# A transformer step with a product-key expert layer: all of u before all of v, and one token tile by indexed fetches

### Which function is being tuned?

```python
idx, gate = top 16 of 256 candidate pairs per head, 8 heads      # 128 of 16384 experts a token
act = gelu(einsum('td,tkd->tk', xblk, expert_u[iblk])) * gblk
out = einsum('tk,tkd->td', act, expert_v[iblk])
```

### What was edited?

- The dense product covers only the 512 prompt tokens in its second half: `TD = 512`, four token tiles, so `y_block` has eight groups (`YG`) instead of ten. z is still computed for all 640 tokens.
- All 128 z tiles run first, then all 32 y blocks. Eight output groups fit in the eight banks, so y is summed in the banks over all blocks (`first`, `last`), and DVE adds the banks to `X` once, at the end. All gelu tiles go through `g_dram`; of each only the 512 columns are loaded back, with a ring of four.
- The gate loop has four passes (`ND`) of 16 z tiles (`ZPT`); a batch follows tiles 4 to 11 of each. Then come 40 tiles (`MID`) and a tail of 12, in which the first eight tiles of v are prepared.
- The last 128 tokens: DVE selects their experts as before (fifth selection), then computes the row numbers of v (`vrow`) and the offsets of the gelu values in `g_dram` (`goff`). In the y stage GpSimd begins 128 indexed fetches of single values (`gather_gelu`, one float for each of 128 tokens) and 128 of rows (`gather_row`, 128 rows of 4 KB, ring of eight). DVE multiplies values and gates (`pick_acts`, eight at a time) and adds each weighted row to `X` (`add_pick`).
- GpSimd takes over all low parts of u and of v, the latter between the fetches. DVE has neither u nor v any more.
- SP's order is written anew for this.

The core of the diff:

```diff
-NTG = T // TG
+TD = SEQ
+ND = TD // P
+NTG = TD // TG
+YG = 2 * ND
-AHEAD = 20
-NA = AHEAD * EB
-TAIL = 2 * EB
-LEAD = NA - 12 * NT - TAIL
+NA = NK
+LEAD = 12
+ZPT = 16
+TAIL = 12
+MID = NK - LEAD - ND * ZPT - TAIL
+VG = 8
...
-            def y_block(par, B, first=False):
+            def y_block(par, B, first=False, last=False):
                 pe.wait_ge(a_sp, B * EB + EB)
                 pe.wait_ge(v_sp, B * EB + EB)
-                for g in range(2 * NT):
-                    if not (first and g < 4):
-                        pe.wait_ge(y_ev, B * (2 * NT) + (g - 3))
+                for g in range(YG):
                     t, half = g // 2, g % 2
-                    bank = 4 + (par * 2 * NT + g) % 4
+                    bank = (4 + g) % 8
+                    if first and g >= 4:
+                        pe.wait_ge(z_ge, NK - 1 if g < 6 else NK)
...
-            with pe.Fori(0, NT) as i:
-                for k in range(12):
-                    z_tile(k % 4, i * 12 + (LEAD + k))
+            with pe.Fori(0, ND) as i:
+                for k in range(ZPT):
+                    z_tile(k % 4, i * ZPT + (LEAD + k))
...
+            y_block(0, 0, first=True)
+            with pe.Fori(0, NBLK // 2 - 1) as i:
                 for s in range(2):
                     y_block(1 - s, i * 2 + (1 + s))
...
+            def feed(par, B):
+                load_gates(par, B)
+                for k in range(EB):
+                    load_v(k, B * EB + k)
                     load_gelu(k, B * EB + k)
...
+            def v_low(k, par, n):
+                pool.wait_ge(v_hi, n + 1)
+                pool.tensor_tensor(v16[:, EB * par + k, 1, :], vst[:, k, :], v16[:, EB * par + k, 0, :],
+                                   ALU.subtract).then_inc(v_sp, 1)
...
+            for k in range(TAIL):
+                if k < 2 * EB:
+                    u_low(k % EB, NK - 2 * EB + k)
+                if 3 <= k < 11:
+                    v_low((k - 3) % EB, (k - 3) // EB, k - 3)
+
+            def gather_gelu(j):
+                pool.indirect_dma_start(gsel[:, j:j + 1], None, g_dram.rearrange("e p (t one) -> (e p t) one", one=1),
+                                        bass.IndirectOffsetOnAxis(ap=goff[:, j:j + 1], axis=0)).then_inc(sp_gel, 16)
+
+            def gather_row(j):
+                pool.indirect_dma_start(vpick[:, j % VG, :], None, v_t.rearrange("e p n -> (e p) n"),
+                                        bass.IndirectOffsetOnAxis(ap=vrow[:, j:j + 1], axis=0))\
+                    .then_inc(sp_row[j % VG], 16)
+
+            pool.wait_ge(sp_idx, 1)
+            pool.wait_ge(z_mm, NK)
+            for s in range(2):
+                pool.wait_ge(gst[s], 16 * (NK // 2))
+            for j in range(VG):
+                gather_gelu(j)
+            for j in range(VG):
+                gather_row(j)
+            for B in range(2, NBLK):
+                if B % 2 == 0:
+                    pool.wait_ge(sp_act, B // 2)
+                    for m in range(VG):
+                        gather_gelu(VG * (B // 2) + m)
+                for k in range(EB):
+                    v_low(k, B % 2, B * EB + k)
+                    j = EB * B + k
+                    pool.wait_ge(sp_acc, CREDIT + j - VG + 1)
+                    gather_row(j)
...
+            def pick_acts(b):
+                dve.wait_ge(sp_gel, b * (16 * VG) + 16 * VG)
+                dve.wait_ge(sp_acc, b * VG + CREDIT)
+                dve.tensor_tensor(asel, gsel[:, bass.ds(b * VG, VG)], sgs[:, bass.ds(b * VG, VG)], ALU.mult)\
+                   .then_inc(sp_act, 1)
+
+            def add_pick(b, m):
+                dve.wait_ge(sp_act, b + 1)
+                dve.wait_ge(sp_row[m], b * 16 + 16)
+                dve.wait_ge(sp_acc, b * VG + (CREDIT + m))
+                dve.scalar_tensor_tensor(out=X[:, ND, :], in0=vpick[:, m, :], scalar=asel[:, m:m + 1], in1=X[:, ND, :],
+                                         op0=ALU.mult, op1=ALU.add).then_inc(sp_acc, 1)
...
+            with dve.Fori(0, NBLK // 2 - 1) as i:
+                pick_acts(i)
+                for s in range(2):
+                    B = i * 2 + (2 + s)
+                    for k in range(EB):
+                        gate_gelu(k, s, B)
+                        add_pick(i, EB * s + k)
+                        gated_low(k, s, B * EB + k)
+            b = P // VG - 1
+            pick_acts(b)
+            for m in range(VG):
+                add_pick(b, m)
+            for g in range(YG):
                 t, half = g // 2, g % 2
+                dve.wait_ge(y_mm, (NBLK - 1) * YG + (g + 1))
                 c = slice(half * 512, half * 512 + 512)
+                dve.tensor_tensor(X[:, t, c], X[:, t, c], PS[:, (4 + g) % 8, :], ALU.add).then_inc(y_ev, 1)
```

More of the change, by code:

```diff
@@ L243, in peer_stream_step @@
         gst = [sem(f"gelu_stored{i}") for i in range(2)]
-        g_in = [sem(f"gelu_loaded{i}") for i in range(2)]
+        g_in = [sem(f"gelu_loaded{i}") for i in range(4)]
         wg_mm = sem("gate_mm_done")
@@ L262, in peer_stream_step @@
         y_ev = sem("y_added")
+        sp_idx = sem("pick_rows_ready")
+        sp_gel = sem("pick_gelu_gathered")
+        sp_act = sem("pick_act_ready")
+        sp_row = [sem(f"pick_row_gathered{i}") for i in range(VG)]
+        sp_acc = sem("pick_added")
         groups = {}
@@ L721, in y_block @@
                             mm = pe.matmul(PS[:, bank, :], a16[:, s, a, t * P:(t + 1) * P],
-                                           v16[:, s, b, half * 512:(half + 1) * 512], start=(e == 0 and x == 0),
-                                           stop=(e == EB - 1 and x == 2))
+                                           v16[:, s, b, half * 512:(half + 1) * 512], start=(first and e == 0 and x == 0),
+                                           stop=(last and e == EB - 1 and x == 2))
                     mm.then_inc(y_mm, 1)
@@ L834, in _ @@
                 sp.sem_inc(wst_s[s], CREDIT)
[L835 to L844, removed]
@@ new lines, in feed @@
+            def feed(par, B):
+                load_gates(par, B)
+                for k in range(EB):
+                    load_v(k, B * EB + k)
+                    load_gelu(k, B * EB + k)
+            with sp.Fori(0, NBLK // 2 - 1) as i:
+                for s in range(2):
+                    feed(s, i * 2 + (2 + s))
+            sp.wait_ge(sp_acc, CREDIT + P)
+            sp.dma_start(y_out[TD:T, :], X[:, ND, :]).then_inc(y_s, 16)
+            for t in range(ND):
+                sp.wait_ge(y_ev, 2 * (t + 1))
@@ L1296, in _ @@
                                .then_inc(wst_s[(j // 2) % 2], 16)
+            n0 = NK - TAIL - MID
+            for k in range(2 * EB):
+                z_out(k, n0 + k, 8 * n0 + 16 * (k // 2))
+            act.wait_ge(tk_exp_in, NT)
+            act.activation(sg, sg, ACT.Exp).then_inc(tk_exp, 1)
+            n0 += 2 * EB
+            with act.Fori(0, MID // EB - 2) as i:
+                for k in range(EB):
+                    z_out(k, i * EB + (n0 + k), i * (8 * EB) + (8 * n0 + 16 * (k // 2)))
             def y_steps(par, B, early=False):
@@ new lines, in _ @@
+            dve.sem_inc(sp_acc, CREDIT)
+            for n in range(2 * EB):
+                k, B = n % EB, n // EB
+                gate_gelu(k, B, B)
+                gated_low(k, B, n)
+            with dve.Fori(0, NBLK // 2 - 1) as i:
+                pick_acts(i)
+                for s in range(2):
+                    B = i * 2 + (2 + s)
+                    for k in range(EB):
+                        gate_gelu(k, s, B)
+                        add_pick(i, EB * s + k)
+                        gated_low(k, s, B * EB + k)
```

247 lines of the change are left out of this document (90 added, 157 removed).

### What does the profiler show before the change?

The page is one execution under the profiler, slowest core; times in us unless marked ns, Lnnn a source line. Parts: engine busy times, 40 slices in busy tenths (PEclk is TensorE's granted clock), DMA queues, the critical chain, the costliest instruction groups (busy, mean ns, idle before and its releaser), DMA issues.

```text
span 2693.0 us, 40543 instructions
## 1 busy us (share of the span) xinstructions
PE 2510.6 (93%) x15847; PEld 1495.3 (56%) x15847; DVE 1592.5 (59%) x2785; ACT 1045.5 (39%) x1340; POOL 401.1 (15%) x209
## 2 busy tenths in 40 slices
PE   6987668997989799999999999999999999999999
PEld 3443544445557577667667644444445665565564
DVE  5143467474459958888887266666665444444443
ACT  5345523444332346567566522222222222223120
POOL 3323122220221232232222200000000000000000
PEclk9998668999989899999999999999999999999999
DMA  4423146325110246566566755454454223223210
GB/s 150 133 78 110 47 162 226 124 90 188 65 64 31 72 133 196 161 205 189 162 196 188 266 191 197 164 199 183 168 198 154 98 90 140 87 99 120 102 40 39
DMA packets 180589, 370.74 MB, mean 138 GB/s; under 512 B 10801, under 2 KB 92738, under 8 KB 172290
## 3 DMA queue, kind: packets, MB, share of 16 engines
q1 hardware_dynamic: 88946, 278.02, 29.4%
q10 hardware_dynamic: 82240, 41.94, 5.4%
q0 software_dynamic: 9296, 49.29, 5.0%
HBM read 292.28 MB, written 76.68 MB: 137 GB/s over the span
## 4 chain that ended last, share of the span: by engine, by line
PE 67%; issue 18%; POOL 5%; DVE 4%; ACT 3%; DMA 2%; SPq 0%; POOLq 0%; DVEq 0%; ACTq 0%
PE banks L721 31%; PE banks L705 16%; PE banks L337 13%; POOL arena L999 4%; PE banks L679 2%; DMA arena<-mv_c 1%; POOL arena L907 1%; ACT arena L1058 1%; PE banks L733 1%; DMA arena<-x_in 1%; PE banks L536 1%; PE banks L328 1%; PE banks L454 0%; PE banks L629 0%; DVE arena L1547 0%
## 5 line engine op out<-in xcount | busy, mean ns | idle before, releaser
L705 PE MATMUL banks<-arena 128*128 128x320 f16 x6144 | 857.9, 302 | 21.9 <-issue 18.4
L721 PE MATMUL banks<-arena 128*128 128x512 f16 x3840 | 833.9, 380 | 4.1 <-DVE arena L1775 4.1
L705 PEld LDWEIGHTS banks<-arena 128*128 128x128 f16 x6144 | 605.1, 99 | 262.7 <-issue 22.6
L721 PEld LDWEIGHTS banks<-arena 128*128 128x128 f16 x3840 | 376.3, 98 | 457.5 <-DVE arena L1775 4.8
L337 PE MATMUL banks<-arena 128*128 128x512 f16 x1632 | 366.1, 387 | 18.6 <-POOL arena L907 11.8
L1775 DVE TENSOR_TENSOR arena<-arena,banks 128x512 f32<-128x512 f32 x320 | 217.4, 685 | 259.1 <-PE banks L721 258.6
L337 PEld LDWEIGHTS banks<-arena 128*128 128x128 f16 x1632 | 161.9, 100 | 218.5 <-issue 22.7
L1244 ACT ACTIVATE arena<-arena 128x1024 f16<-128x1024 f32 x128 | 133.7, 1045 | 350.3 <-PE banks L721 350.3
L999 POOL TENSOR_TENSOR arena<-arena 128x1024 f16<-128x1024 f32 x84 | 192.4, 2293 | 517.9 <-ACT arena L1271 469.4
L1247 ACT ACTIVATE arena<-banks 128x640 f32<-128x640 f32 x128 | 90.1, 704 | 420.3 <-PE banks L705 420.3
L907 POOL TENSOR_TENSOR arena<-arena 128x2048 f16<-128x2048 f32 x40 | 162.8, 4075 | 391.4 <-ACT arena L1015 391.2
(11 more groups left out here) (212 smaller groups left out, 2080.2 us busy)
## 6 DMA issues: line engine op xcount, KB each, us to landing
arena<-u_t SPq DMA_DIRECT2D x128, 512.0 KB, 3.9
arena<-v_t SPq DMA_DIRECT2D x128, 512.0 KB, 4.6
w_dram<-arena ACTq DMA_DIRECT2D x20, 2048.0 KB, 11.8
arena<-w_dram SPq DMA_DIRECT2D x32, 1280.0 KB, 5.5
g_dram<-arena SPq DMA_DIRECT2D x80, 320.0 KB, 2.4
arena<-g_dram SPq DMA_DIRECT2D x80, 320.0 KB, 6.3
arena<-w_in SPq DMA_DIRECT2D x12, 1024.0 KB, 5.2
arena<-bias_p POOLq DMA_DIRECT2D x32, 256.0 KB, 3.1
```

The costliest lines, as they stand in the source:

```text
L705: mm = pe.matmul(PS[:, 2 * (k % 2) + i, 0:320], u16[:, k % 4, a, kk, :], b[:, kk, 320 * i:320 * i + 320], start=(kk == 0 and x == 0), stop ...
L721: mm = pe.matmul(PS[:, bank, :], a16[:, s, a, t * P:(t + 1) * P], v16[:, s, b, half * 512:(half + 1) * 512], start=(e == 0 and x == 0), st ...
```

### How fast was the old version?

| | |
|---|---|
| median of three runs | 2689.08 us (2686.07 to 2694.71) |
| profiled execution | 2694.8 us |
| its span, first to last instruction | 2693.0 us |
| mean granted TensorE clock | 0.959 of full speed |
| PE busy | 2510.6 us, 93% |
| DVE busy | 1592.5 us, 59% |
| ACT busy | 1045.5 us, 39% |
| POOL busy | 401.1 us, 15% |
| DMA traffic | 370.74 MB |

### What was expected?

PE was taken to bound the kernel, without pause in y and with gaps before it. 2693.0 - 165.8 - 14.6 - 28.1 - 4.2 + 7 = 2487.3 us of span, adjusted to 2486 us; range 2466 to 2640.

### Faster or slower?

The kernel now needs 6.8% less time.

| | before | after |
|---|---|---|
| median | 2691.47 us (4 runs, 2686.07 to 2694.71) | 2506.02 us (4 runs, 2502.05 to 2510.79) |
| ratio | | 0.9318, 95% interval 0.9304 to 0.9333 |
| profiled execution, span | 2694.8, 2693.0 us | 2507.68, 2505.9 us |
| POOL busy | 401.1 us | 1070.9 us |
| DMA traffic | 370.74 MB | 444.47 MB |

The change makes the kernel 185 us faster, 6.8%. The forecast was 2486 us with a range of 2466 to 2640: the time is inside, the direction right, and 20 us of the gain are missing. The stretches of the changed kernel answer to the earlier trace rows (length, then busy us and count of PE, PEld, which is TensorE's weight loading, DVE, ACT and POOL, then clock, DMA share, GB/s); the z stage ends and y begins at 1809.56 us.

A forecast was written before the change was run, and what follows sets the result against it.

The forecast's parts named there:

- theory A: In y, GpSimd's work stays hidden under PE's pair of blocks; 2468 to 2505 us by itself, chance 0.60.
- rival B: In y, GpSimd sets the pace as a queue, POOL over 90% busy; 2588 us at 1.8 us a fetch, chance 0.22.
- Steps 1 and 2: On PE, two of ten output groups per y block go, 165.8 us less; the fifth gate pass goes, 14.6 us less.
- Step 3: Gate loop: passes of 16 z tiles instead of 12 end PE's waits for DVE's selection, 28.1 us less.
- Step 4: y sums stay in the banks, so PE's wait for DVE's additions at the start of y goes, 4.2 us less.
- Step 5: All gelu tiles go through memory, 48 more stores beside z tiles; hidden, costing nothing.
- Step 6: GpSimd in y: 37.5 us a pair at 1.2 us a fetch, hidden under PE's 41.4; deciding point 1.44 us a fetch.
- Step 7: Entry into y: PE stalls 4.2 us behind GpSimd's fetches and low parts, then 2.6 us of slower tiles; 7 us more.
- Step 8: DVE in y: delayed by GpSimd's operations to 14.8 of 20.7 us a block, still hidden.
- Step 9: Transfers in y: 6.29 MB a block, 304 GB/s at a share of 0.79 to 0.85, hidden with little to spare.
- Rival D: In y, the transfers bind; 2672 us at 234 GB/s, 2539 us at 280 GB/s, chance 0.10.
- Rival C: In y, fetches and DVE take turns, so a pair sums both engines; 2740 us at 1.2 us a fetch, chance 0.08.

### Why the prediction came out as it did

The direction, the range and where the gain comes from (steps 1 to 4) were right. The point was 20 us low, and one step gives most of that: the forecast theory A, GpSimd hidden under PE's pair, did not hold, by 1.5 us a pair. The time is 1 us above A's own span of 2468 to 2505 and inside the range because the range had room for rival B. Step by step:

- **Steps 1 and 2** (165.8 and 14.6 us): right. The pair has 192 matmuls in 41.6 us, and the gate stretch has four passes.
- **Step 3** (28.1 us): right in its reason, which the passes of 12 tiles show by bringing the waits back, and nearly in size. From 1005.19 to 1809.56 are 804.4 us, with 112 x 6.52 + 32 x 1.79 + 1.3 = 788.8 us of work: 15.6 us of gaps, forecast 14.7. Their make-up differs: the gap at 1383.42 did not come, three waits for ACT's gelu did.
- **Step 4** (4.2 us): the bank wait is gone, and it was worth more. Before, the 2232 matmuls behind it took 484.6 us (1554.80 to 2039.40), where 0.2158 us each give 481.7: 2.9 us of slower work that the step left out. The trace of before shows the clock behind that wait at 0.50 (the columns of the earlier trace rows):

```profile
1554.00:1560.00 6.00, 5.20 (x13) 1.90 (x14) 5.20 (x9) 1.92 (x3) 0.00 (x0) 0.50 0.52 182
```

- **Step 5** (nothing): right in sum; y begins at 1809.56, and by the steps it was to begin at 1810.7.
- **Step 6 failed, and it is the main part of the miss.** It said that "a pair takes GpSimd 18.3 + 16 x 1.2 = 37.5 us, under 41.4: hidden by PE". The price of a fetch was good, 1.16 against 1.2 us, and the low part 2.20 against 2.293. What was left out was between the instructions: 3.1 us of issue gaps and 3.2 us of waits for DVE a pair. In the terms of the deciding point, (42.95 - 8 x 2.20)/16 = 1.58 us a fetch with all that stands beside it, where (41.44 - 17.6)/16 = 1.49 would have been hidden; that is also over the 1.44 us that the prediction named as its own sign of being wrong. The remark that "the wait is short" since a buffer was used eight steps before was the error: the additions run eight rows behind the fetches, so the one that frees the buffer is just the one that stands still beside the low part. The pair passes 41.44 by 1.5 us, times 15 is 22.7 us. So it was rival B, by a hair; the forecast gave it 0.22. B's sign of a busy share over 90% did not come (82 to 86%), since gaps and waits don't count as busy; its other sign, PE waiting for a low part, did.
- **Luck in step 6.** Its two prices were a little high, by 1.4 us a pair together; with them the pair would have come to 43.8 us and the miss would have been larger. And 1.2 us was right for a mixture that the step didn't reckon with: 0.95 us for a fetch by itself and, on average, 0.2 us of standing beside DVE, 3.3 us a pair.
- **Step 7** (a stall of 4.2 us and 2.6 of slower work behind it): 6.64 us measured, and the next 192 matmuls took 43.28 instead of 41.60 us, 1.7 more. Together 8.3 against 7. The stall is longer because the 24 fetches took 31.7 us (1813.58 to 1845.25), 1.32 each with their gaps, where 28.8 were counted. The 1.7 us are within the 22.7 us of the pairs, whose pace GpSimd sets.
- **Step 8**: right that DVE is stretched and stays hidden from PE. It was forecast at 14.8 of 20.7 us a block (71%) and is at 75%. Where it went wrong is that a stretched DVE is not free for GpSimd.
- **Step 9**: 304 GB/s at a share of 0.79 to 0.85 was forecast, 304 at 0.81 measured. Rival D did not happen: with the low parts on DVE the same rate, 302 GB/s, went beside a PE at 100%.

The sum with the measured entries: 22.7 (pairs) + 0.9 (gaps) - 0.2 (entry) - 2.0 (the z stage began its gate loop that much earlier, at 1005.19 against 1007.23) = 21.4 us. The 2.9 us that step 4 left out come off: 18.5 us, against 18.6 us between the spans 2505.9 and 2487.3.

**Rival C**, fetches that take turns with DVE, was given 0.08 and priced at 2740 us as a full sum over both engines. Its mechanism is partly real: a fetch lasts 0.93 us at the least and up to 1.77 us in the change, and up to 2.89 us with the low parts on DVE. But it isn't a sum, because fetches and DVE operations mostly lie beside each other; the pair is 43, not 58 us. The rule of the Trainium skill (SBUF — State Buffer, Who interferes with whom) on two SBUF inputs is borne out for GpSimd's subtraction by the addition's 3.54 against 1.27 us. Whether a fetch is held by the reading of its indexes or by the writing of its descriptors no run here tells.

### What carries over to other kernels?

Price an engine's list with what lies between its instructions: here 36 us of work per pair needed 43 us, and a busy share of 82 to 86% was already the bound. Two engines that exclude each other must be costed together, and a dependence from one back to the other turns the standing still of the one into a wait of the other. Moving 8 operations per pair to the engine that looked busier made both engines less loaded (DVE from 75 to 68, GpSimd from 82 to 58 us of 100), because most of the exclusion went with them; so try the assignment that ends the exclusion before the one that evens out the busy shares.

### What was not expected of the hardware?

- A fetch by index costs GpSimd the same for 128 single floats and for 128 rows of 4 KB (means 1.161 and 1.151 us, least 0.94 and 0.93), with 0.30 us between two fetches, and 0.16 us between a subtraction and a fetch. In a row without DVE beside them, one begins every 1.25 us.
- The same work in another order cost 18 us more. The eight fetches no longer filled the time in which nothing else was allowed, and about half of the loss came from slower matmuls behind the gaps that this left.
- PE's work behind a gap can be slower. Behind the change's gaps of 0.9 to 1.7 us a pair took 41.60 us; the clock from 1900 to 2000 us, with one such gap of 1.66 and one of 0.89, was 1.00. Behind the one of 6.64 us the clock was 0.68 for the next 5 us, and behind one of 2.21 us (at 2116 us) 0.65 for 4 us; behind 8 to 9 us in every pair (values fetched twice) the pair took 43 to 44 us. The length of the gap alone doesn't decide: behind another one of 2.21 us (at 2203 us) the pair took 41.60, and with the values between the rows gaps of 2.0 us had 43.29 us behind them six times and 41.60 eight times. The lower of the two levels, 1.2 GHz, is seen by itself in the first 4 us behind the gap of 5.04 us without row additions: granted 0.50.
